# The low half of every second weight chunk in the pairs stage is made by ScalarE and an accumulating transfer

### Which function is being tuned?

```python
h = rmsnorm(x, g_norm[layer])
proj = h @ w_in[layer]
a_u, a_v, a_gate, q, k, v, b_gate, gate_logits = jnp.split(proj, splits, axis=-1)
y_a = chunked_spatial_gating(jax.nn.gelu(a_u), jax.nn.gelu(a_v),
                             w_s[layer], b_s[layer], g_v[layer]) * jax.nn.silu(a_gate)
y_b = dilated_attention(q, k, v) * jax.nn.silu(b_gate)
g_a, g_b = jnp.split(jax.nn.sigmoid(gate_logits), N_BRANCHES, axis=-1)
merged = g_a * (y_a @ w_proj_a[layer]) + g_b * (y_b @ w_proj_b[layer])
x = x + merged @ w_out[layer]
```

### Which lines change?

In the pairs stage, every second chunk (k = 1, 3, ..., 53, counted from the stage's first) gets its low half in another way. ScalarE, which has just written `wh`, writes a second pass over the raw chunk to `wl` with the factor -1, and GpSimd issues a transfer that adds the raw chunk to it. VectorE leaves these chunks out. TensorE waits for the transfer before the chunk's job, and the load of chunk k+2 waits for it before it overwrites the raw slot. GpSimd's loop over pairs becomes unrolled, with the additions and the masks in one order. Some semaphores of VectorE's that only order an instruction behind the one before are merged into one (left out here).

```diff
+def added_chunk(c):
+
+    k = c.static - CHUNK0["pairs"]
+    return k if c.i is None and 0 <= k < COUNTS["pairs"][0] - 1 and k % 2 else None
...
@@ sync, place(c, k, m)
                 wait(sp, lo_made, at)
+                added = added_chunk(c + -2)
+                if added is not None:
+                    sp.wait_ge(low_added[added // 2 % 2], 16 * (added // 4 + 1))
                 return raw[:, c.slot(2), 0:k * m].rearrange("p (k m) -> p k m", k=k)
...
@@ gpsimd
-            with pool.Fori(0, PAIRS) as i:
-                at = now(pool, 32 * i + 32)
-                pool.wait_ge(table_made, 1)
-                pool.wait_ge(gating_landed, at)
+            def add_raw(k):
+
+                c = CHUNK0["pairs"] + k
+                pool.wait_ge(minus_high_made, k // 2 + 1)
+                pool.dma_start(wl[:, c % 4, :], raw[:, c % 2, :], accum_op=ALU.add).then_inc(low_added[k // 2 % 2], 16)
+
+            pool.wait_ge(table_made, 1)
+            done = 1
+            for i in range(PAIRS):
+                first = jobs_of(i)[3]
+                while done < first:
+                    add_raw(done)
+                    done += 2
+                pool.wait_ge(gating_landed, 32 * i + 32)
                 pool.affine_select(out=ws, in_=ws, compare_op=ALU.is_ge, fill=0.0, base=0, pattern=[[-1, P]],
                                    channel_multiplier=1).then_inc(ws_masked, 1)
+            while done < COUNTS["pairs"][0] - 1:
+                add_raw(done)
+                done += 2
...
@@ tensor, job
                 wait(pe, lo_made, (c + 1).v())
+                added = added_chunk(c)
+                if added is not None:
+                    pe.wait_ge(low_added[added // 2 % 2], 16 * (added // 4 + 1))
...
@@ scalar, split(c)
                 act.activation(wh[:, c.slot(4), 0:size], raw[:, c.slot(2), 0:size], ACT.Copy).then_inc(hi_made, 1)
+                if added_chunk(c) is not None:
+                    act.activation(wl[:, c.slot(4), :], raw[:, c.slot(2), :], ACT.Copy, scale=-1.0)\
+                        .then_inc(minus_high_made, 1)
...
@@ vector, lower(c)
+                if added_chunk(c) is not None:
+                    return
                 size = chunk_size(c.static)
                 dve.wait_ge(hi_made, (c + 1).v())
                 dve.tensor_tensor(wl[:, c.slot(4), 0:size], raw[:, c.slot(2), 0:size],
-                                  wh[:, c.slot(4), 0:size].bitcast(F32), ALU.subtract).then_inc(lo_made, 1)
+                                  wh[:, c.slot(4), 0:size].bitcast(F32), ALU.subtract)\
+                    .then_inc(lo_made, 2 if added_chunk(c + 1) is not None else 1)
```

More of the change, by code:

```diff
@@ L313, in build @@
         total_split = sem("total_split")
+        minus_high_made = sem("minus_high_made")
+        low_added = [sem("low0_added"), sem("low1_added")]
         x_landed = [sem(f"x{q}_landed") for q in range(QT)]
         xsq_made = sem("xsq_made")
-        deviations_placed, deviations_spread, h_restored = (
-            sem(n) for n in ("deviations_placed", "deviations_spread", "h_restored"))
-        x_std, x_rstd, xn_made = sem("x_std"), sem("x_rstd"), sem("xn_made")
+        deviations_placed, deviations_spread = sem("deviations_placed"), sem("deviations_spread")
+        x_std, xn_made = sem("x_std"), sem("xn_made")
         raw_landed = [sem("raw0_landed"), sem("raw1_landed")]
@@ L334, in build @@
         z_made, tap_done = sem("z_made"), sem("tap_done")
-        bias_made = sem("bias_made")
         second_scores_ready = sem("second_scores_ready")
@@ L345, in build @@
         xv_ready, xv_placed = sem("xv_ready"), sem("xv_placed")
-        xs_ready, xmax_made, xp_made, xrden_made, xp_scaled = (
-            sem(n) for n in ("xs_ready", "xmax_made", "xp_made", "xrden_made", "xp_scaled"))
+        xs_ready, xmax_made, xp_made, xp_scaled = (
+            sem(n) for n in ("xs_ready", "xmax_made", "xp_made", "xp_scaled"))
         xpt_ready, xpt_act, xpt_dve = sem("xpt_ready"), sem("xpt_copied_scalar"), sem("xpt_copied_vector")
@@ L363, in build @@
         hsq_made, hsq_added = sem("hsq_made"), sem("hsq_added")
-        xmin_made, mem_high, mem_low = sem("xmin_made"), sem("mem_high"), sem("mem_low")
+        mem_high, mem_low = sem("mem_high"), sem("mem_low")
         fin_scaled_vector, fin_scaled_scalar = sem("fin_scaled_vector"), sem("fin_scaled_scalar")
@@ L370, in build @@
         token_rstd = sem("token_rstd")
-        gate_total, gate_std_made, gate_rstd_made, atok_placed = (
-            sem(n) for n in ("gate_total", "gate_std_made", "gate_rstd_made", "atok_placed"))
+        gate_total, gate_std_made, atok_placed = (
+            sem(n) for n in ("gate_total", "gate_std_made", "atok_placed"))
         ws_masked, wst_ready, wst_placed = sem("ws_masked"), sem("wst_ready"), sem("wst_placed")
@@ L1820, in x_normed @@
                     dve.wait_ge(x_std, q + 1)
-                    dve.reciprocal(rstd[:, q:q + 1], std[:, q:q + 1]).then_inc(x_rstd, 1)
-                    dve.wait_ge(x_rstd, q + 1)
+                    step(dve.reciprocal(rstd[:, q:q + 1], std[:, q:q + 1]))
                 else:
@@ L1878, in _ @@
                     for f in range(DT):
-                        dve.tensor_tensor(h[:, f, :], h[:, f, :], tr[0][:], ALU.mult).then_inc(h_restored, 1)
+                        dve.tensor_tensor(h[:, f, :], h[:, f, :], tr[0][:], ALU.mult)
                 if m == 3:
@@ L2074, in x_maxima @@
                     s_, k = X_BANKS[hd % 2][b], 4 * (hd % 2) + 2 * b
-                    dve.tensor_reduce(xnmax[:, k:k + 2], s_[:].rearrange("p (q k) -> p q k", q=2), AX_X, ALU.min)\
-                        .then_inc(xmin_made, 1)
-                    dve.wait_ge(xmin_made, 2 * hd + b + 1)
+                    step(dve.tensor_reduce(xnmax[:, k:k + 2], s_[:].rearrange("p (q k) -> p q k", q=2), AX_X, ALU.min))
                     dve.tensor_tensor(xnmax[:, k:k + 2], xnmax[:, k:k + 2], rstd[:, 2 * b:2 * b + 2], ALU.mult)\
@@ L2084, in x_scale @@
                     dve.wait_ge(xp_made, 4 * hd + 2 * b + 2)
-                    dve.reciprocal(xrden[:, k:k + 2], xden[:, k:k + 2]).then_inc(xrden_made, 1)
-                    dve.wait_ge(xrden_made, 2 * hd + b + 1)
+                    step(dve.reciprocal(xrden[:, k:k + 2], xden[:, k:k + 2]))
                     p_ = xp[:, hd % 2, 2 * b:2 * b + 2, :]
@@ L2300, in _ @@
             dve.wait_ge(gate_std_made, 1)
-            dve.reciprocal(gate_rstd, gate_std).then_inc(gate_rstd_made, 1)
-            dve.wait_ge(gate_rstd_made, 1)
+            step(dve.reciprocal(gate_rstd, gate_std))
             dve.wait_ge(pool_made, 4)
@@ L2307, in mask @@
                 dve.wait_ge(logits_made, n.times(4, 1))
-                dve.scalar_tensor_tensor(bias[:], dist[:], consts[:, bass.ds(4 + k, 1)], nlog[:], ALU.mult, ALU.add)\
-                    .then_inc(bias_made, 1)
-                dve.wait_ge(bias_made, (n + (1 - HEADS)).v())
+                step(dve.scalar_tensor_tensor(bias[:], dist[:], consts[:, bass.ds(4 + k, 1)], nlog[:], ALU.mult, ALU.add))
             def scale_probs(n):
```

### What did one profiled run look like?

How to read it: one execution, slowest core, us unless ns; L and a number is a source line. 1 busy time by engine, 2 the same in 40 slices (tenths; PEclk the granted TensorE clock), 3 DMA queues, 4 the chain that set the end, 5 groups by cost and what they waited for, 6 DMA issues and landing times.

```text
span 1348.7 us, 17627 instructions
## 1 busy us (share of the span) xinstructions
PE 1334.4 (99%) x6397; PEld 1094.9 (81%) x6397; DVE 939.1 (70%) x1503; ACT 586.7 (43%) x990; POOL 70.7 (5%) x60
## 2 busy tenths in 40 slices
PE   7999999999999999999999999999999999999998
PEld 6787777788888888888888888888888888888886
DVE  7868888885576543355445563599889988995685
ACT  7535655564555432114333344734333433333234
POOL 1000000102002000000013300000000000000000
PEclk9999999999999999999999999999999999999999
DMA  5333333243323333323333342323233223323332
GB/s 164 94 93 79 73 74 89 63 141 97 107 80 107 95 93 110 93 76 112 94 93 93 94 121 83 97 78 93 73 98 95 82 76 89 87 74 109 98 106 94
DMA packets 224104, 127.02 MB, mean 94 GB/s; under 512 B 21234, under 2 KB 214851, under 8 KB 224034
## 3 DMA queue, kind: packets, MB, share of 16 engines
q1 hardware_dynamic: 222418, 123.47, 31.9%
q10 hardware_dynamic: 1616, 2.62, 0.6%
HBM read 123.98 MB, written 2.10 MB: 93 GB/s over the span
## 4 chain that ended last, share of the span: by engine, by line
PE 97%; DVE 2%; ACT 1%; issue 0%; ACTq 0%; DVEq 0%
PE lin L668 26%; PE lin L671 26%; PE lin L672 26%; PE ob L1095 1%; PE sc L760 1%; PE sc L1051 1%; PE sc L1054 1%; PE sc L1055 1%; PE tr L773 1%; PE ob L797 1%; PE sc L784 1%; PE tr L1054 1%; PE lin L1054 1%; PE tr L1055 1%; PE lin L1055 1%; PE tr L1051 1%
## 5 line engine op out<-in xcount | busy, mean ns | idle before, releaser
L1719 DVE TENSOR_TENSOR wl<-raw,wh 128x1024 fp32r<-128x1024 f32 (+2 forms) x235 | 287.2, 1230 | 62.1 <-ACT wh L1228 57.7
L1228 ACT ACTIVATE wh<-raw 128x1024 fp32r<-128x1024 f32 (+2 forms) x235 | 238.8, 1022 | 134.9 <-DMA raw<-in_w_mlp_dram 44.2
L668 PE MATMUL lin<-uh,wh 128*128 128x512 f32 x624 | 249.8, 400 | 0.5 <-DVE ul L1791 0.4
L672 PE MATMUL lin<-uh,wl 128*128 128x512 f32 x624 | 243.2, 390 | 0.0
L671 PE MATMUL lin<-ul,wh 128*128 128x512 f32 x624 | 243.1, 390 | 0.0
L668 PE MATMUL lin<-vh,wh 128*128 128x512 f32 x512 | 202.6, 396 | 0.2 <-DVE te L2369 0.2
L671 PE MATMUL lin<-vl,wh 128*128 128x512 f32 x512 | 199.6, 390 | 0.0
L672 PE MATMUL lin<-vh,wl 128*128 128x512 f32 x512 | 199.3, 389 | 0.0
L668 PEld LDWEIGHTS lin<-uh,wh 128*128 128x128 f32 x624 | 117.2, 188 | 27.8 <-issue 4.4
L671 PEld LDWEIGHTS lin<-ul,wh 128*128 128x128 f32 x624 | 117.3, 188 | 25.1 <-issue 2.2
L672 PEld LDWEIGHTS lin<-uh,wl 128*128 128x128 f32 x624 | 117.1, 188 | 24.7
(11 more groups left out here) (555 smaller groups left out, 2085.2 us busy)
## 6 DMA issues: line engine op xcount, KB each, us to landing
raw<-in_w_in_dram SPq DMA_DIRECT2D x100, 512.0 KB, 3.8
raw<-in_w_mlp_dram SPq DMA_DIRECT2D x64, 512.0 KB, 4.0
raw<-in_w_out_dram SPq DMA_DIRECT2D x16, 512.0 KB, 3.7
raw<-in_w_xkv_dram SPq DMA_DIRECT2D x8, 512.0 KB, 3.7
raw<-in_w_proj_b_dram SPq DMA_DIRECT2D x8, 512.0 KB, 3.8
raw<-in_w_proj_a_dram SPq DMA_DIRECT2D x8, 512.0 KB, 3.7
xtok<-in_x_dram ACTq DMA_DIRECT2D x4, 512.0 KB, 5.0
raw<-in_w_mla_out_dram SPq DMA_DIRECT2D x4, 512.0 KB, 3.5
```

What stands on the lines that cost most here:

```text
L668: ins = pe.matmul(o, wh[:, slot, at], xh_, start=start, stop=False)
L672: return pe.matmul(o, wl[:, slot, at], xh_, start=False, stop=stop)
L1228: act.activation(wh[:, c.slot(4), 0:size], raw[:, c.slot(2), 0:size], ACT.Copy).then_inc(hi_made, 1)
L1719: dve.tensor_tensor(wl[:, c.slot(4), 0:size], raw[:, c.slot(2), 0:size], wh[:, c.slot(4), 0:size].bitcast(F32), ALU.subtract).then_inc(lo_ ...
```

### How long did it take before?

| | |
|---|---|
| time, median of 2 runs | 1350.19 us (1349.98 to 1350.4) |
| span of the profiled execution | 1348.7 us |
| its own busy shares | TensorE 99%, VectorE 70%, ScalarE 43%, GpSimd 5% |
| chain of work that ended last | TensorE 97%, VectorE 2%, ScalarE 1% |
| VectorE low halves (L1719), whole kernel | 235, 287.2 us |
| ScalarE high halves (L1228), whole kernel | 235, 238.8 us |

### Did it help?

New time over old: 1.0185, so slower.

| | median us | against before, 95% interval | span of the profiled execution |
|---|---|---|---|
| before | 1350.19 | | 1348.7 |
| changed | 1375.32 (1374.91 to 1375.72) | 1.0185 [1.0156, 1.0215] | 1373.1 |

The account below looks back on a forecast made before the run. The prediction took an always busy TensorE to bound the pairs stage, with VectorE's relief worth about zero. It summed 1350 + 12 (three mask stalls) + 2 (odd delays) = 1364 us, range 1354 to 1402.

Parts of the forecast that it names:

- No gain from relieving VectorE: Pairs stage: TensorE is never idle, so taking 27 subtractions, 33 us, from VectorE gains about zero.
- Three stalls of some 4 us: Pairs 1, 3 and 5: gating mask queues on GpSimd behind a late chunk's addition, stalling TensorE some 4 us each.
- three times: 12 us: Pairs 1, 3 and 5: TensorE's stall of some 4 us for the mask, counted three times, adds 12 us.
- only three pairs: GpSimd's mask order: a stall was counted in pairs 1, 3 and 5 alone, 12 us in all.
- The addition's length: Tightest chunk in the pairs stage: the addition takes 4 to 5 us, just fitting the 5.3 us left after two passes.
- The feared way to 1415 us: Raw slot: load, two passes and addition loop in 13.9 us against 10.9 if the addition takes 8 us; about 1415 us.
- The reserve of 2 us for odd delays: Pairs stage, transfer term: 2 us added to the sum for odd delays, as the addition itself just fits.

### Why was the prediction right in sign and short in size?

**The cause.** The time was lost because the mask of the gating weights stood behind an addition in GpSimd's queue, and TensorE waited for the mask. With nothing changed but the masks moved ahead of the additions, the kernel took 1352.69 us instead of 1375.32, against 1350.24 before. With the mask held back in three pairs of the kernel before, and no additions at all, it took 1365.81.

**No gain from relieving VectorE: right.** The prediction said that 33 us off VectorE gain about zero, because TensorE is never idle in the stage. With the masks ahead of the additions, VectorE was 30 us less busy (909.2 against 939.1) and the kernel still 2.45 us above before.

**Three stalls of some 4 us: right.** The prediction saw that in three pairs the mask would stand behind an addition that ScalarE prepares too late, and put each stall at some 4 us. The changed kernel has three of 4.3 us.

**The step that was mis-sized: "three times: 12 us".** A stall was priced as the time that TensorE stands still, and the clock behind it at nothing. Behind each of the three, TensorE ran at 1.2 GHz for about 5 us, which cost some 2.3 us more: about 7 us that the sum did not have, so that the three stalls cost some 20 us and not 12. The windows behind the first show a granted clock of 0.52 and 0.62, where the kernel before had 1.00. With only the masks of these three pairs moved ahead, and every addition left in place, 18.8 us came back. The Trainium skill, "TensorE: Matmul & The Clock Gate", section "What's actually happening", says that the array's clock is gated to one of two rates according to how busy it has lately been, with the slower one as the default. The trace agrees, with matmuls 0.43 us apart behind the gap and 0.22 us once it had recovered.

**A smaller miss: only three pairs.** The prediction counted no stall for the masks of the other pairs. Four of them waited too: the first pair for 1.7 us and three more for about 0.3 us each, 2.5 us in all. In the third pair ScalarE's second pass began at 978.23, GpSimd's issue at 979.56 and the mask at 980.12, and TensorE was held until 980.99. With the masks ahead of the additions, one wait of 0.3 us was left.

**The addition's length: right.** It was taken as 4 to 5 us and measured 4.5. The feared way to 1415 us was the slot's loop, in which the load, ScalarE's two passes and the addition must follow one another. It never held TensorE after the first chunk, but it fits closely: with every mask ahead, two additions in a row were issued at 1083.16 and 1093.96 us, 10.8 us apart, and ScalarE waited 1.37 us for the load between them; two jobs of 24 matmuls at 0.227 us take 10.9 us. The Trainium skill, "DMA: Bandwidth & Descriptors", section "Anatomy of one DMA — SWDGE (gpsimd) path", has a fit of 2.0 us plus the bytes at 436 GB/s for transfers that GpSimd issues; for 512 KB that is an estimate of 3.2 us. The measured 4.5 us of this accumulating transfer, beside loads on other queues, is longer, and decides.

**The reserve of 2 us for odd delays: luck.** No wait was named for it. The wait for the first addition took 2.0 us, which it happens to match, and the masks of the other pairs took 2.5 us more.

**The sum.** 1364 forecast, plus 7 for the clock, 2.5 for the masks of the other pairs and 1 for 4.3 instead of 4 us per stall, makes 1374.5; 1375.3 was measured.

### What carries over to other kernels?

Before an operation that waits is put into the queue of an engine that had slack, look at what else that queue serves in order: in the kernel before, the small mask was done 5.9 to 10.5 us before it was wanted, and one wait ahead of it put it on TensorE's path. Price a stall of a saturated TensorE as the stall plus the slow stretch that may follow, here 4.3 + 2.3 us. And taking work off an engine at 90% bought nothing where another had no gap at all.

### What the chip showed that was not expected

- The same gap did not always have the same price. Of three waits of 2.3 us (the mask held only until ScalarE's first pass), the clock was low behind two and held through one. A single wait of about 2 us for the first addition left it at 1.00 in the changed kernel and in the one with every mask ahead, and was followed by a mean of 0.83 over 10 us in the one with the masks of only the three pairs ahead. All three waits of 4.3 us in the changed kernel were followed by a slow stretch, and so were all three of 3.2 us when the mask was held back without any addition.
- Issuing an accumulating transfer put off the mask behind it by about the 0.86 us of the issue's own row. The mask's row began 0.55 us after that of the issue (932.82 to 933.37), but each of the eight such rows was 0.62 us long, where the median of the kernel before, with no issue ahead of the mask, was 0.33.
- 27 such transfers raised the share of the transfer engines in the stage from 0.29 to 0.49, and to 0.50 or more with every mask ahead, while the median weight load in the whole kernel went only from 3.8 to 3.9 us.
